# Order of gate evictions and exponentials on ScalarE in local and latent attention

### Which function is being tuned?

```python
u = modulate(rmsnorm(h, g_mix_pre[l]), mod[0], mod[1])
t = mixer_inputs(jnp.split(u @ w_in[l], IN_OFFSETS, axis=-1), ...)   # q, k, v of all mixers, and the gates
y_a = window_gqa(...)     # "a": 8 heads of 64, window of 128 each way, sinks, context keys
y_b = mlstm_bidir(...)
y_c = mla_attn(...)       # "c": 4 heads, scores = q_nope.k_nope + q_rope.k_rope, value width 128
y_d = diff_attn(...)      # "d": 4 heads, two softmax maps each
merged = sum(sigmoid(gates[i]) * (y @ w_branch[i]) for i, y in enumerate((y_a, y_b, y_c, y_d)))
h = h + mod[2] * rmsnorm(merged @ w_out, g_mix_post[l])
h = h + mod[5] * rmsnorm(swiglu(modulate(rmsnorm(h, g_ffn_pre[l]), mod[3], mod[4])), g_ffn_post[l])
```

### What does the change do?

In ScalarE's attend, in "a" and "c" and at odd jobs except the last, the loop that evicts every gate chunk finished by the end of quota i now also stands ahead of the exponentials of job i+1, and so ahead of the copy of a finished tile (yt_copy) too. The loop at the old place then finds nothing left at these jobs. Even jobs and "d" are as before.

```diff
@@ ScalarE, attend, for i in range(len(jobs)) @@
                     fill_split(i)
                     if kind == "d" and i > late and (i - late) % heads == 0:
                         yt_copy()
+                    if kind != "d" and i % 2 and i + 1 < len(jobs):
+                        while evicted < plan.done[i]:
+                            fill_evict(evicted)
+                            evicted += 1
                     if i + 1 < len(jobs) and (kind == "d" or i % 2):
                         exps(i + 1)
                     if kind == "d" and i + 2 == len(jobs):
...
                     if kind != "d" and i > late and (i - late) % heads == 0:
                         yt_copy()
                     while i + 1 < len(jobs) and evicted < plan.done[i]:
                         fill_evict(evicted)
                         evicted += 1
                     pt_copy(i)
```

### Where does the old version spend its time?

How to read it: one execution, slowest core, us unless ns; L and a number is a source line. 1 busy time by engine, 2 the same in 40 slices (tenths; PEclk the granted TensorE clock), 3 DMA queues, 4 the chain that set the end, 5 groups by cost and what they waited for, 6 DMA issues and landing times.

```text
span 3111.6 us, 45472 instructions
## 1 busy us (share of the span) xinstructions
PE 3029.5 (97%) x17980; PEld 2738.2 (88%) x17980; DVE 1703.9 (55%) x3073; ACT 1143.2 (37%) x1939; POOL 193.9 (6%) x157
## 2 busy tenths in 40 slices
PE   8999999999999999999999999999999999999999
PEld 7999978998898899999999988877877887888887
DVE  4844377333367866773222586547444588655334
ACT  5244244333313544212222443435333236532323
POOL 0011100200020000000000000110100210000000
PEclk8999999999999999999999999999999999999999
DMA  9412311320252024531222453241320621443333
GB/s 297 131 37 95 113 42 28 129 62 28 82 169 68 28 95 149 163 114 55 69 67 60 150 172 97 64 140 42 116 72 31 196 69 55 159 139 93 107 93 101
DMA packets 353388, 309.28 MB, mean 99 GB/s; under 512 B 40670, under 2 KB 329388, under 8 KB 351788
## 3 DMA queue, kind: packets, MB, share of 16 engines
q1 hardware_dynamic: 331022, 240.65, 26.0%
q10 hardware_dynamic: 22174, 65.99, 5.9%
HBM read 272.89 MB, written 33.29 MB: 98 GB/s over the span
## 4 chain that ended last, share of the span: by engine, by line
PE 48%; DVE 7%; ACT 2%; issue 1%; DMA 1%; POOL 0%; ACTq 0%; POOLq 0%; DVEq 0%
PE ps L1127 31%; PE ps L1481 5%; PE ps L1139 4%; DVE space L2687 2%; PE ps L1517 2%; PE ps L1559 1%; PE ps L1545 1%; DVE w_lo L2373 1%; DMA space<-in_w_mod 1%; PE ps L1511 1%; PE ps L1577 1%; DVE mx L2956 0%; DVE space L2820 0%; PE ps L1731 0%; DVE u_lo L2828 0%
## 5 line engine op out<-in xcount | busy, mean ns | idle before, releaser
L1127 PE MATMUL ps<-u_hi,w_hi 128*128 128x384 f32 (+1 forms) x1912 | 555.5, 351 | 2.9 <-DVE w_lo L2373 2.3
L1127 PE MATMUL ps<-u_hi,w_lo 128*128 128x384 f32 (+1 forms) x1912 | 550.4, 348 | 0.0
L1127 PE MATMUL ps<-u_lo,w_hi 128*128 128x384 f32 (+1 forms) x1912 | 550.2, 348 | 0.0
L2373 DVE TENSOR_TENSOR w_lo<-w_raw,w_hi 128x2048 fp32r<-128x2048 f32 x129 | 297.2, 2304 | 321.0 <-ACT w_hi L1776 317.1
L1127 PEld LDWEIGHTS ps<-u_hi,w_hi 128*128 128x128 f32 x1912 | 347.3, 188 | 23.6 <-DVE w_lo L2373 3.3
L1127 PEld LDWEIGHTS ps<-u_hi,w_lo 128*128 128x128 f32 x1912 | 349.5, 188 | 18.6
L1127 PEld LDWEIGHTS ps<-u_lo,w_hi 128*128 128x128 f32 x1912 | 349.5, 188 | 17.9
L1481 PE MATMUL ps<-u_hi,w_hi 128*128 128x384 f32 (+1 forms) x816 | 304.0, 373 | 9.9 <-ACT space L2140 7.9
L1776 ACT ACTIVATE w_hi<-w_raw 128x2048 fp32r<-128x2048 f32 x129 | 246.1, 1908 | 154.8 <-issue 64.6
L1481 PE MATMUL ps<-u_hi,w_lo 128*128 128x384 f32 (+1 forms) x816 | 294.7, 361 | 0.2
L1481 PE MATMUL ps<-u_lo,w_hi 128*128 128x384 f32 (+1 forms) x816 | 293.6, 360 | 0.0
(11 more groups left out here) (340 smaller groups left out, 5393.0 us busy)
## 6 DMA issues: line engine op xcount, KB each, us to landing
w_raw<-in_w_in SPq DMA_DIRECT2D x288, 256.0 KB, 3.8
w_raw<-in_w_gate_up SPq DMA_DIRECT2D x176, 256.0 KB, 3.9
space<-in_w_mod SPq DMA_DIRECT2D x40, 1024.0 KB, 5.4
w_raw<-in_w_down SPq DMA_DIRECT2D x114, 192.0 KB, 2.9
w_raw<-in_w_branch SPq DMA_DIRECT2D x64, 256.0 KB, 3.7
w_raw<-in_w_out SPq DMA_DIRECT2D x48, 256.0 KB, 3.7
m_scratch<-space ACTq DMA_DIRECT2D x3, 3072.0 KB, 10.0
space<-in_w_mod SPq DMA_DIRECT2D x16, 512.0 KB, 9.7
```

The costliest lines, as they stand in the source:

```text
L1127: last = nc.tensor.matmul(ps[:, 2 * (t % 2) + b, 0:a1 - a0], wv[w][:, k, j * P:(j + 1) * P], xx[:, k, a0:a1], start=(k == 0 and w == 0 and ...
L2373: V.tensor_tensor(w_lo[slot][:, :], w_raw[slot][:, :], w_hi[slot][:, :].bitcast(F32), ALU.subtract).then_inc(w_lo_done, 1)
```

### How fast was the old version?

| what | value |
|---|---|
| time, median of 3 runs | 3115.13 us (3113.11 to 3116.95) |
| profiled execution | 3113.42 us, span 3111.6 us |
| TensorE (PE) busy | 3029.5 us, 97% |
| TensorE weight loads (PEld) | 2738.2 us, 88% |
| VectorE (DVE) busy | 1703.9 us, 55% |
| ScalarE (ACT) busy | 1143.2 us, 37% |
| chain that ended last | PE 48%, DVE 7%, ACT 2% of the span |
| mean granted clock | 0.995 |

### Faster or slower?

New time over old: 1.0084, so slower.

The changed kernel takes 3142.43 us, the kernel before 3114.52 us in the same comparison. The 3142.43 us are the median of six executions, of which one, at 14590.5 us, was disturbed; the median of the other five is 3140.80 us, slower by 26.3 us, and the ratio of 1.0084 (95% interval 1.0074 to 1.0095) is that of the undisturbed executions.

The account below looks back on a forecast made before the run. The prediction took TensorE to bound the kernel where the change acts. It added 20 us of stalls in latent attention to 3115 us and took off 5 us saved in local attention: 3130 us, range 3120 to 3137 us.

Parts of the forecast that it names:

- TensorE bounds latent and local attention: Where the change acts: TensorE is busy nearly throughout, so its own waits move the end and idle ScalarE costs nothing.
- the loss comes from seven jobs of latent attention: Jobs 5, 9, 13, 17, 21 of layer 0 and 5, 13 of layer 1: late tile copies stall TensorE, 20 us.
- The size of those stalls: Latent attention, seven jobs: 2.2 us once and 3.0 us six times, 20 us.
- exponentials which come later elsewhere in latent attention are hidden: Latent attention outside the seven jobs: exponentials also come later, but the next quota hides that; no time added.
- The saving in local attention: Fill products' waits for ScalarE's eviction, 5.4 us in layer 0 and 2.7 in layer 1: about 5 of 8.1 us saved.
- The sum of waits as the whole price: Whole kernel: only added stalls and saved waits change the time, 3115 + 20 - 5 = 3130 us.
- The case given for the other side: Local attention gives back all 8.1 us, latent stalls halve to 10 us: 3117 us, no change; within 0.2% chance 0.08.

### Why the direction was right and the time too low

The main cause of the loss: in latent attention ScalarE now waits in its queue for the end of a gate chunk before it copies a finished tile out of PSUM bank 4 (y_hi by ScalarE, then y_lo by VectorE), and TensorE, which needs that bank, stands still seven times, 19.8 us in all where it had not waited at all; the products behind five of these waits then run at half the clock, which costs another 8.5 us.

- That TensorE bounds latent and local attention, so that its waits move the end: this held. In latent attention it had been busy for 142.5 of 144 us in layer 0 and 102.9 of 105 us in layer 1, and the 19.8 us of added waits came out as 18.3 us in the length of these two phases, beside what the clock cost.
- That the loss comes from seven jobs of latent attention, at which a finished tile of y in PSUM must be copied away before TensorE may transpose the next probabilities: this held, and it is the main cause. With the early eviction at these seven jobs alone the kernel took 3144.74 us against 3115.94 us before; with the whole change but the tile copied out first it took 3113.84 us against the same 3115.94 us.
- The size of those stalls, forecast as 20 us: they measured 18.3 us (12.8 in layer 0, 5.5 in layer 1). At the first of them a wait of 0.46 us for the eviction, which the kernel before had, is gone; the rest of the difference between 19.8 and 18.3 us was not traced. This term was close.
- That exponentials which come later elsewhere in latent attention are hidden: this held. With the early eviction at the seven jobs alone the stalls cost 12.8 us in layer 0 and 5.4 in layer 1, as much as with it at every odd job.
- The saving in local attention, forecast as 5 us, came to 2.0 us (1.3 in layer 0, 0.7 in layer 1). The step that failed added up 5.4 us of waits of the weight loads in layer 0 as if all of it were TensorE's loss, and took 5 of 8.1 as saved. The matmuls had waited only 3.6 us there, which fell to 1.2 us, and in layer 1 2.7 us, which fell to 0.6. Part of that came back at the value products, whose wait for the later copies of the probabilities grew from 0.5 to 1.3 us in layer 0 and from 0.2 to 1.2 us in layer 1.
- The sum of waits as the whole price: this is the step that put the time outside its range. It counted only the stalls and put what follows them at nothing. The products behind a stall are slower too: behind five of the seven waits the granted clock fell from 1.00 to 0.50 for about 3.4 us, 1.7 us each, 8.5 us in all. With TensorE given 14 useless products to do in each wait, the waits of the copy itself lasting as long, the clock stayed at 1.00 and the kernel took 3134.04 us. Each against the kernel before in its own comparison, that is 17.6 us of loss in place of 26.3, or 8.7 us less, with an uncertainty of some 6 us by the two intervals; the two phases of the traces give 8.2 us (6.6 and 1.6). The other executions point the same way: their mean granted clock is 0.992 to 0.994 in the five undisturbed ones of the changed kernel and 0.994 to 0.997 in the eight with the waits filled. The traces here agree in two of the seven waits (near 805 and 2426 us), where the clock is at 0.50 when the matmuls resume; at three the matmuls resumed at 1.00 and slowed 0.7 to 1.3 us later, and at two the clock did not fall.

By the trace of the changed kernel, then: 18.3 us of stalls, 8.5 us of slower clock, 2.0 us back in local attention, and 1.1 us in stretches that the change doesn't touch (one more half-clock stretch between the layers than before, and 0.6 us less at the end), which makes 25.9 us against 25.8 of the span. The 1.1 us are not put down to the change: where such stretches fall outside latent attention differs from kernel to kernel. The forecast had 15 us. The clock it left out (8.5) and the saving it put too high (3.0) make up for most of what is missing, and the stalls it put 1.7 us too high hide a little of it.

The case given for the other side, that local attention gives back all 8.1 us and overlapping copies halve the stalls, did not occur: local attention gave 2.0 us, and the chain eviction, exponentials, y_hi, y_lo ran one behind the other with no more than hand-overs between.

### What carries over to other kernels?

Moving an instruction up an in-order queue moves its wait up with it: ask when what it waits for is done, and what else now stands behind that wait. Here an eviction that frees one bank (worth 2.0 us in local attention) went ahead of a copy that had been ready microseconds before and that frees the bank TensorE needs next; with the copy first, then the eviction, the kernel took 3113.84 us against 3115.94 us before, the same within the noise. When TensorE is the bound, price a new stall of 2 to 3 us at more than its length, as the products behind it may run at half rate: here 8.5 us over seven stalls, 1.2 us each on average. And take TensorE's loss from the waits of its matmuls: a wait of the weight loads at the same line overlaps with it and can be longer (5.4 us against 3.6).

### What did the runs show of the hardware that was not expected?

Waits of 2.43 to 3.0 us of TensorE between dense stretches were followed by the half-rate clock in five of seven cases in the changed kernel, and again in five of seven, but not the same five, with the early eviction at the seven jobs alone (stretches from 744, 774, 809, 2375 and 2430 us). So a stall of the same length does or doesn't bring it, and its price is an average: 1.7 us when it comes. The fall can come after TensorE has resumed: at the first wait the transposes start at 711.69 us at full rate, and the products slow down near 713; at the fourth (transposes from 805.2 us) they are slow from the start. What decides between the two outcomes isn't shown by these runs. Where each wait was filled with 14 useless products, TensorE's longest idle time left there was 0.4 us, and no such stretch followed any of the seven waits in the two kernels traced.
